# Stick-breaking attention with additive masks on TensorE and a regrouped order on ScalarE

## The chip, the cores and the metric

One core of a Trainium2 chip runs the whole program. The metric is device time in microseconds; 0.2% of it is 3.9 us.

## What is computed

One inference step of a decoder with two layers, for a prompt of 256 tokens and a group of 8 x 8 sample tokens, all in float32. Layer 0: causal pooling and forgetting attention, cross-attention, a dense SwiGLU. Layer 1: a convolution module and stick-breaking attention, cross-attention, a mixture of 8 experts. The change is in the stick-breaking attention:

```python
def stick_breaking_attention(q, k, v, q_pos, k_pos):
    scale = HEAD_DIM ** -0.5

    def block(qb, pb):
        z = jnp.einsum('bqhd,bkhd->bhqk', qb, k, preferred_element_type=jnp.float32) * scale
        mask = k_pos[None, :] < pb[:, None]
        log_not = jnp.where(mask, jax.nn.log_sigmoid(-z), 0.0)
        csum = jnp.cumsum(log_not, axis=-1)
        log_a = jax.nn.log_sigmoid(z) + csum[..., -1:] - csum
        a = jnp.where(mask, jnp.exp(log_a), 0.0)
        return jnp.einsum('bhqk,bkhd->bqhd', a.astype(v.dtype), v)
    ...
```

## The kernel before

Five instruction streams (TensorE, ScalarE, VectorE, GpSimd, SyncE for loads) are written out by hand, each in a fixed order; semaphores join them. TensorE writes into 8 PSUM banks taken in rotation: `open_bank` (L508) waits until the last reader of a bank's former content has counted up `free[b]`. So what TensorE does next can depend on a reader of something opened 8 banks ago, and everything behind it on TensorE waits too.

Layer 1's attention treats 8 prompt heads and then 4 groups of samples. A prompt head has 128 x 384 scores in one bank (`stick_scores`, L642). ScalarE turns them into log(1 + exp(-|z|)) with Abs, Exp and Ln (`log1p`, L1913), VectorE makes softplus and log-sigmoid from that (L2510, L2512: the second frees the scores' bank), masks the former on the diagonal blocks (L2515), sums it along the keys with a scan (L2521), adds (L2527); ScalarE takes the exponential with the row's total as bias (`weights`, L1926), VectorE masks again (`finish`, L2534), TensorE transposes the weights (L698), ScalarE copies the transposes out, together with the cached keys of that head's turn and, for an odd head, the pair's output (`head_out`, L1829: PT, big, h in the trace), TensorE multiplies by the values (L707, L708). Exp and Ln lie in different table sets, and a change between them has an ACT_TABLE_LOAD.

The order on TensorE (`self_attention`, L796): scores of heads 0 to 3, the LayerNorm's mean (L657) and variance (L663) for the convolution module, then for each head: scores of heads 4 and 5 ahead of head 0's transposes, of heads 6 and 7 ahead of head 2's; the head's transposes, one transpose of cached keys (L639), the head's values. The mean and the variance take part in the same rotation. The banks around it, in the order in which they are opened:

```
convolution state, prompt 1, samples 2; scores 0 to 3: 5, 6, 7, 0; mean 1; variance 2; scores 4: 3, 5: 4
head 0: transposes 5, keys 6; output pair 0: 7; head 1: 0, keys 1; spread of the norm 2; scores 6: 3, 7: 4
head 2: 5, keys 6; output 1: 7; head 3: 0, keys 1; head 4: 2, keys 3; output 2: 4; head 5: 5, keys 6
head 6: 7, keys 0; output 3: 1; head 7: 2, keys 3; sample scores 0: 4, 1: 5
```

The order on ScalarE (L1935 to L1960): `log1p` of pair 0, the copies of the convolution state (`state_out`), the squares for the variance (L1938), `log1p` of pair 1, then for each pair: weights, `log1p` two pairs ahead, copies of both heads; behind the last pair the SiLU of the convolution (L1949). VectorE (L2536 to L2561): the centring (L2828), log weights of pair 0, variance, log weights of pair 1, then for each pair: second mask, log weights two pairs ahead, key copies, and once the scaling of the convolution (L2559).

The samples come in two halves of two groups. TensorE makes their scores (L722, L734), transposes cached keys for the other half (first half only), does a part of the output projection (L544), and then transposes the groups' weights (L766) and multiplies by the cached values (L778). ScalarE does Abs, Exp, Ln for one group after the other (`stick_before`), VectorE L2482 to L2488 for each, ScalarE the exponential (L1910), VectorE the second mask (L2494). SyncE issues loads in order: keys of the second half, each when the buffer's former keys are transposed (L1280), then a wait for the SiLU, then the first half's values (L1304).

## Time and profile before

| | us |
|---|---|
| median of 3 runs | 1945.5 |
| lowest, highest | 1944.2, 1948.27 |
| the profiled execution | 1949.97 |
| its span in the trace | 1948.1 |

The page of the profile gives, over the span, TensorE busy 93%, VectorE 65%, ScalarE 55%; the expert layers take the second half. The stick-breaking attention lies between 705 and 833 us. Below, lines of a timeline give the start and the duration of an instruction, or of several of one kind merged, the engine, the line of the code, what it writes and reads, and in brackets the engine's idle time ahead of it with what ended that. PE is TensorE (in records: one float32 product counts as two), ACT is ScalarE, DVE is VectorE, SP is SyncE. PEclk is the granted clock of TensorE, 1.00 being 2.4 GHz.

### The profile page before, as it was taken

How to read it: one execution, taken by the hardware profiler on the slowest of the kernel's cores; microseconds unless marked ns; L12 is line 12 of the kernel's file. 1: busy time of each engine (PE TensorE's matmuls, PEld its weight loads, DVE VectorE, ACT ScalarE, POOL GpSimd, SP SyncE). 2: the span in 40 equal slices, each digit the busy share in tenths (PEclk: the TensorE clock that was granted, in tenths of full speed). 3: DMA queues.
4: the chain of work that ended last, by engine and by line, in shares of the span. 5: the costliest groups of instructions: out<-in, count | busy, mean ns of one | idle time of the engine just before them, and what ended most of it. 6: DMA issues, size and time to landing. Idle time of an engine off the chain costs nothing.

```text
span 1948.1 us, 23753 instructions
## 1 busy us (share of the span) xinstructions
PE 1820.1 (93%) x8733; PEld 1427.6 (73%) x8733; DVE 1269.4 (65%) x1223; ACT 1065.6 (55%) x1054; POOL 172.1 (9%) x169
## 2 busy tenths in 40 slices
PE   7988988899998977997799999999999999999997
PEld 5776434899997965435488888888888888888784
DVE  5533133544436774223398888988989989889795
ACT  4433113423215447313287777777787777877663
POOL 4320010000002840010100000000000000000010
PEclk9989999899998987999799999999999999999999
DMA  9442316554425532414499999999999999999993
GB/s 304 158 155 60 119 65 223 157 170 131 151 98 192 205 125 69 133 69 162 152 356 386 367 393 368 388 385 370 392 367 390 381 372 389 358 397 368 384 373 140
DMA packets 236737, 497.88 MB, mean 256 GB/s; under 512 B 14994, under 2 KB 46882, under 8 KB 236653
## 3 DMA queue, kind: packets, MB, share of 16 engines
q1 hardware_dynamic: 223629, 479.11, 68.4%
q0 software_dynamic: 4544, 13.57, 2.0%
q10 hardware_dynamic: 8496, 4.33, 0.8%
q8 instruction: 39, 0.64, 0.1%
q14 instruction: 29, 0.24, 0.0%
HBM read 480.46 MB, written 17.35 MB: 256 GB/s over the span
## 4 chain that ended last, share of the span: by engine, by line
PE 52%; DMA 2%; DVE 2%; issue 1%; ACT 1%; POOL 0%; DVEq 0%; SPq 0%; ACTq 0%; POOLq 0%
PE bank L1144 44%; PE bank L544 4%; DMA big<-in_we_down 1%; PE bank L1203 1%; DMA small_ring<-in_we_down 1%; PE bank L1116 0%; PE bank L639 0%; DVE small_ring_r L2943 0%; DVE big_r L2943 0%; PE bank L1154 0%; PE bank L1181 0%; PE bank L907 0%; ACT big_r L1717 0%; ACT small_ring_r L1717 0%; PE bank L778 0%
## 5 line engine op out<-in xcount | busy, mean ns | idle before, releaser
L1717 ACT ACTIVATE big_r<-small_ring 128x2048 fp32r<-128x2048 f32 x240 | 456.2, 1916 | 135.8 <-DMA small_ring<-in_we_up 45.6
L2943 DVE TENSOR_TENSOR small_ring_r<-small_ring,big_r 128x2048 fp32r<-128x2048 f32 x192 | 436.6, 2288 | 36.4 <-ACT big_r L1717 34.1
L1144 PE MATMUL bank<-big_r,hT_r 128*128 128x512 f32 x1024 | 384.0, 393 | 1.6 <-DVE kM_r L2949 1.6
L1144 PE MATMUL bank<-small_ring_r,hT_r 128*128 128x512 f32 x768 | 300.9, 392 | 0.0
L1144 PE MATMUL bank<-big_r,kM_r 128*128 128x512 f32 x704 | 274.1, 389 | 0.0
L2943 DVE TENSOR_TENSOR big_r<-big,small_ring_r 128x2048 fp32r<-128x2048 f32 x96 | 219.3, 2290 | 38.6 <-ACT small_ring_r L1717 38.6
L1144 PEld LDWEIGHTS bank<-big_r,hT_r 128*128 128x128 f32 x1024 | 192.3, 188 | 41.1 <-issue 1.8
L1717 ACT ACTIVATE small_ring_r<-big 128x2048 fp32r<-128x2048 f32 x96 | 183.4, 1916 | 50.2 <-DMA big<-in_we_up 27.1
L1144 PEld LDWEIGHTS bank<-small_ring_r,hT_r 128*128 128x128 f32 x768 | 144.2, 188 | 29.9
L1144 PEld LDWEIGHTS bank<-big_r,kM_r 128*128 128x128 f32 x704 | 132.3, 188 | 26.5
L1717 ACT ACTIVATE big_r<-big 128x2048 fp32r<-128x2048 f32 x59 | 113.2, 1919 | 43.5 <-DMA big<-in_we_down 13.6
L2943 DVE TENSOR_TENSOR big_r<-big,big_r 128x2048 fp32r<-128x2048 f32 x48 | 109.9, 2290 | 34.9 <-ACT big_r L1717 34.9
L544 PE MATMUL bank<-small_ring,h 128*128 128x512 f32 (+1 forms) x288 | 127.8, 595 | 2.9 <-ACT h L1717 2.9
L1144 PE MATMUL bank<-big_r,PT_r 128*128 128x512 f32 x416 | 112.6, 389 | 0.8 <-DVE PT_r L2964 0.8
L1019 PE MATMUL bank<-hT_r,big_r 128*128 128x320 f32 x352 | 109.8, 312 | 2.6 <-DVE v_r L2700 2.6
L1019 PE MATMUL bank<-hT_r,small_ring_r 128*128 128x320 f32 x352 | 109.4, 311 | 0.0
L544 PEld LDWEIGHTS bank<-small_ring,h 128*128 128x128 f32 (+1 forms) x288 | 48.0, 172 | 71.5 <-issue 71.4
L1144 PE MATMUL bank<-big_r,kN_r 128*128 128x512 f32 x352 | 97.9, 401 | 1.6 <-DVE kN_r L2964 1.5
L1144 PE MATMUL bank<-small_ring_r,PT_r 128*128 128x512 f32 x352 | 98.1, 389 | 0.1
L2708 DVE TENSOR_TENSOR L<-S,bank 128x320 f32<-128x320 f32 x22 | 10.7, 487 | 130.8 <-PE bank L1019 130.8
L2403 DVE TENSOR_TENSOR x<-x,bank 128x512 f32<-128x512 f32 (+1 forms) x24 | 16.4, 685 | 116.2 <-PE bank L544 116.2
L1144 PEld LDWEIGHTS bank<-big_r,PT_r 128*128 128x128 f32 x416 | 78.0, 188 | 17.4 <-DVE PT_r L2964 1.2
(400 smaller groups left out, 2902.5 us busy)
## 6 DMA issues: line engine op xcount, KB each, us to landing
small_ring<-in_we_gate SPq DMA_DIRECT2D x80, 1024.0 KB, 6.1
small_ring<-in_we_up SPq DMA_DIRECT2D x64, 1024.0 KB, 5.7
big<-in_we_down SPq DMA_DIRECT2D x64, 1024.0 KB, 5.8
big<-in_we_up SPq DMA_DIRECT2D x48, 1024.0 KB, 6.6
small_ring<-in_we_down SPq DMA_DIRECT2D x48, 1024.0 KB, 5.6
big<-in_we_gate SPq DMA_DIRECT2D x32, 1024.0 KB, 5.2
small_ring<-in_w_gate SPq DMA_DIRECT2D x11, 1024.0 KB, 5.4
small_ring<-in_w_up SPq DMA_DIRECT2D x11, 1024.0 KB, 7.9
```

The lines of the kernel that those rows point to most:

```text
L544: ins = mm(bank[b][0:ROWS[t], 0:cols], xT[:, k, t0:t0 + ROWS[t]], w[:, k, col0:col0 + cols], start=k == 0, stop=k == nk - 1)
L1019: ins = mm(bank[bk][:, 0:T], w[wa][:, m, k, f2 * P:(f2 + 1) * P], ffn_x[:, k, :] if xa == 0 else ffn_xlo[k // 4][:, k % 4, :], start=k == ...
L1144: ins = mm(dst, x_hi_lo[xa][kk], wcols, start=(m < 2 or j == 0) and kk == 0 and (xa, wa) == (0, 0), stop=(m < 2 or j == STAGES - 1) and kk ...
L1203: ins = tr(bank[b][:, c * P:(c + 1) * P], moe_hid[j % 2][:, c * P:(c + 1) * P], ident)
L1717: return A(out, in_, ACT.Copy)
L2403: V.tensor_tensor(xs, xs, bank[b][0:ROWS[t], :], ALU.add).then_inc(free[b], 1)
L2708: V.tensor_tensor(ffn_hid[f2], ffn_s[f2], bank[FFN_UP][:, 0:T], ALU.mult).then_inc(ffn_h, 1)
L2943: V.tensor_tensor(low[i % PRING], raw[i % PRING], high[i % PRING].bitcast(F32), ALU.subtract) \
```

## The change

The 0/1 masks become tables of 0 and -1e30, and TensorE adds them to the scores by a product with the identity: two of 128 columns for a prompt head, one of 64 for a sample group. Both of VectorE's masks go, on heads and groups, and TensorE waits for ScalarE's exponential in place of VectorE's second mask. On ScalarE `log1p` is split into `small_exp` (Abs, Exp) and `log1p` (Ln) over lists of heads, with four heads at first, ahead of the convolution state's copies; behind a pair's weights come its copies, and the next heads' logarithms come later. `stick_before` treats both groups together.

```diff
@@ -101,10 +101,11 @@
...
-        "strict": (j < i).astype(np.float32),
+        "stick_mask": np.where(j < i, 0, NEG).astype(np.float32),
...
-        "new_strict": np.concatenate([(o & (ns[None, :] < rs)) for o in own], 1).astype(np.float32),
+        "new_stick": np.concatenate([np.where(o & (ns[None, :] < rs), 0, NEG) for o in own], 1)
+                       .astype(np.float32),
...
@@ -643,8 +644,9 @@
                 c = hd // 2
                 b = open_bank("s", 1, hd)
                 for qt in range(2):
-                    ins = mm(bank[b][:, qt * P:(2 * qt + 1) * P], qz[:, c, hd % 2, qt * P:(qt + 1) * P],
-                             kN[:, c, 0:(qt + 1) * P], start=True, stop=True)
+                    mm(bank[b][:, qt * P:(2 * qt + 1) * P], qz[:, c, hd % 2, qt * P:(qt + 1) * P],
+                       kN[:, c, 0:(qt + 1) * P], start=True, stop=False)
+                    ins = mm(bank[b][:, 2 * qt * P:(2 * qt + 1) * P], ident, C("stick_mask"), start=False, stop=True)
                 ins.then_inc(full[b], 1)
 
             def layernorm_sums():
@@ -691,7 +693,7 @@
             def prompt_values(l, hd, between):
                 probs = Pr[hd % 2] if l == 0 else stick_P[hd % 4]
                 for qt in range(2):
-                    pe.wait_ge(*(at("probs", 0, "p", hd, qt) if l == 0 else at("probs", 1, "p", hd)))
+                    pe.wait_ge(*(at("probs", 0, "p", hd, qt) if l == 0 else at("stick_exp", hd)))
                     if qt == 0:
                         b = open_bank("pt", l, hd)
                     for kt in range(qt + 1):
@@ -731,7 +733,9 @@
                         mm(old[b2], ln1_t[0:NSAMP, g * P + 64 * b2:g * P + 64 * b2 + 64],
                            view(C("ones")[0:NSAMP], 0, [[0, 2], [1, P]]), start=False, stop=True)
                 for c in range(NCH):
-                    ins = mm(new, q[:, g, c, :], kN[:, c, SEQ:T], start=c == 0, stop=l == 1 and c == 3)
+                    mm(new, q[:, g, c, :], kN[:, c, SEQ:T], start=c == 0, stop=False)
+                if l == 1:
+                    ins = mm(new, ident, C("new_stick", g * NSAMP, NSAMP), start=False, stop=True)
                 if l == 0:
                     mm(new, ln1_t[0:NSAMP, g * P:(g + 1) * P], C("ones", 0, NSAMP)[0:NSAMP],
                        start=False, stop=False)
@@ -760,7 +764,7 @@
                 for t, half in ((0, 0),) if hf == 0 else ((0, 1),):
                     out_tile(l, t, half)
                 for g in gs:
-                    pe.wait_ge(*at("probs", l, "s", g))
+                    pe.wait_ge(*(at("probs", 0, "s", g) if l == 0 else at("stick_exp", "s", g)))
                     b = open_bank("pts", l, g)
                     for kt in range(2):
                         tr(bank[b][:, kt * P:(kt + 1) * P], Pr[g % 2][:, kt * P:(kt + 1) * P], ident)
@@ -1896,29 +1900,36 @@
                     ahead(0, hf, 0)
                     sample_out(0, hf)
 
-            def stick_before(i, bkey, ukey, n, dst):
-
-                b = take(*bkey)
-                A(dst, bank[b][:, 0:n], ACT.Abs).then_inc(*sets("abs", *ukey))
-                act.wait_ge(*at("abs", *ukey))
-                A(dst, dst, ACT.Exp, scale=-1.0).then_inc(*sets("exp_abs", *ukey))
-                act.wait_ge(*at("exp_abs", *ukey))
-                A(L[i % 2][:, 0:n], dst, ACT.Ln, bias=1.0).then_inc(*sets("log1p", *ukey))
+            def stick_before(gs):
+
+                for g in gs:
+                    k, n = ("pt", NH - 2 + g) if g < 2 else ("pts", g - 2)
+                    b2, use2 = banks.of(k, 1, n)
+                    act.wait_ge(full[b2], use2)
+                    b = take("ss", 1, g)
+                    A(Pr[g % 2][:, 0:T], bank[b][:, 0:T], ACT.Abs).then_inc(*sets("abs", "s", g))
+                for g in gs:
+                    act.wait_ge(*at("abs", "s", g))
+                    A(Pr[g % 2][:, 0:T], Pr[g % 2][:, 0:T], ACT.Exp, scale=-1.0).then_inc(*sets("exp_abs", "s", g))
+                for g in gs:
+                    act.wait_ge(*at("exp_abs", "s", g))
+                    A(L[g % 2][:, 0:T], Pr[g % 2][:, 0:T], ACT.Ln, bias=1.0).then_inc(*sets("log1p", "s", g))
 
             def stick_exp(i, ukey, n, dst):
                 act.wait_ge(*at("log_a", *ukey))
                 A(dst, L[i % 2][:, 0:n], ACT.Exp, bias=a_nm[i % 4][:, 0:1]).then_inc(*sets("stick_exp", *ukey))
 
             def stick_attention():
-                def log1p(pair):
-
-                    heads = (2 * pair, 2 * pair + 1)
+                def small_exp(heads):
+
                     for hd in heads:
                         b = take("s", 1, hd)
                         A(stick_S[hd % 4], bank[b][:, 0:3 * P], ACT.Abs).then_inc(*sets("abs", hd))
                     for hd in heads:
                         act.wait_ge(*at("abs", hd))
                         A(stick_S[hd % 4], stick_S[hd % 4], ACT.Exp, scale=-1.0).then_inc(*sets("exp_abs", hd))
+
+                def log1p(heads):
                     for hd in heads:
                         act.wait_ge(*at("exp_abs", hd))
                         A(stick_L[hd % 4], stick_S[hd % 4], ACT.Ln, bias=1.0).then_inc(*sets("log1p", hd))
@@ -1932,28 +1943,33 @@
                                     bias=a_nm[hd % 4][:, qt:qt + 1])
                         ins.then_inc(*sets("stick_exp", hd))
 
-                log1p(0)
+                small_exp(range(4))
+                log1p(range(4))
                 state_out("cst")
                 act.wait_ge(*at("cent"))
                 A(squares, conv, ACT.Square).then_inc(*sets("cent_sq"))
-                log1p(1)
-                for pair in range(NH // 2):
-                    weights(pair)
-                    if pair + 2 < NH // 2:
-                        log1p(pair + 2)
-                    head_out(1, 2 * pair)
-                    head_out(1, 2 * pair + 1)
-                    if pair == 3:
-                        act.wait_ge(*at("scaled"))
-                        for c in range(NCH):
-                            A(yT[:, c, :], conv[:, c, :], ACT.Silu, bias=chan[:, 3, c:c + 1],
-                              scale=chan[:, 2, c:c + 1]).then_inc(*sets("y_mix", c))
+                weights(0)
+                head_out(1, 0)
+                head_out(1, 1)
+                weights(1)
+                small_exp((4, 5))
+                log1p((4, 5))
+                head_out(1, 2)
+                head_out(1, 3)
+                small_exp((6, 7))
+                weights(2)
+                log1p((6, 7))
+                head_out(1, 4)
+                head_out(1, 5)
+                weights(3)
+                head_out(1, 6)
+                head_out(1, 7)
+                act.wait_ge(*at("scaled"))
+                for c in range(NCH):
+                    A(yT[:, c, :], conv[:, c, :], ACT.Silu, bias=chan[:, 3, c:c + 1],
+                      scale=chan[:, 2, c:c + 1]).then_inc(*sets("y_mix", c))
                 for hf in range(2):
-                    for g in (2 * hf, 2 * hf + 1):
-                        k, n = ("pt", NH - 2 + g) if g < 2 else ("pts", g - 2)
-                        b2, use2 = banks.of(k, 1, n)
-                        act.wait_ge(full[b2], use2)
-                        stick_before(g, ("ss", 1, g), ("s", g), T, Pr[g % 2][:, 0:T])
+                    stick_before((2 * hf, 2 * hf + 1))
                     for g in (2 * hf, 2 * hf + 1):
                         stick_exp(g, ("s", g), T, Pr[g % 2][:, 0:T])
                     ahead(2, hf, 0)
@@ -2474,32 +2490,19 @@
                         freed(banks.of("ss", 0, g)[0])
                     attention_residuals(0, hf)
 
-            def stick(i, bkey, ukey, n, probs, masked, mask):
+            def stick(i, bkey, ukey, n, probs):
 
                 b, use = banks.of(*bkey)
                 dve.wait_ge(*at("log1p", *ukey))
                 Sn, Ln = S[i % 2][:, 0:n], L[i % 2][:, 0:n]
                 step(V.scalar_tensor_tensor(Sn, bank[b][:, 0:n], 0.0, Ln, ALU.max, ALU.add))
-                m = Sn[:, masked:n]
                 V.scalar_tensor_tensor(Ln, bank[b][:, 0:n], 0.0, Ln, ALU.min, ALU.subtract).then_inc(free[b], 1)
-                step(V.tensor_tensor(m, m, mask, ALU.mult))
                 step(V.tensor_tensor_scan(probs, Sn, Sn, 0.0, ALU.add, ALU.bypass))
                 step(V.tensor_tensor(Ln, Ln, probs, ALU.add))
                 V.tensor_scalar(a_nm[i % 4][:, 0:1], probs[:, n - 1:n], -1.0, None, ALU.mult) \
                     .then_inc(*sets("log_a", *ukey))
 
-            def stick_finish(ukey, probs, masked, mask, key):
-                dve.wait_ge(*at("stick_exp", *ukey))
-                m = probs[:, masked:]
-                V.tensor_tensor(m, m, mask, ALU.mult).then_inc(*sets("probs", 1, *key))
-
             def stick_attention():
-                strict2 = view(C("strict"), 0, [[0, 2], [1, P]])
-
-                def diagonal(a384):
-
-                    return view(a384, 0, [[2 * P, 2], [1, P]])
-
                 def log_weights(pair):
 
                     heads = (2 * pair, 2 * pair + 1)
@@ -2511,13 +2514,9 @@
                         dve.wait_ge(*at("softplus", hd))
                         V.scalar_tensor_tensor(Ln, z, 0.0, Ln, ALU.min, ALU.subtract).then_inc(free[b], 1)
                     for hd in heads:
-                        m = diagonal(stick_S[hd % 4])
-                        V.tensor_tensor(m, m, strict2, ALU.mult).then_inc(*sets("masked", hd))
-                    for hd in heads:
                         if hd >= 4:
                             take("pt", 1, hd - 4)
-                        dve.wait_ge(*at("masked", hd))
-
+                        dve.wait_ge(*at("softplus", hd))
                         V.tensor_tensor_scan(stick_P[hd % 4], stick_S[hd % 4], stick_S[hd % 4], 0.0,
                                              ALU.add, ALU.bypass).then_inc(*sets("summed", hd))
                     for hd in heads:
@@ -2526,12 +2525,6 @@
                                         ALU.mult)
                         V.tensor_tensor(stick_L[hd % 4], stick_L[hd % 4], stick_P[hd % 4], ALU.add) \
                             .then_inc(*sets("log_a", hd))
-
-                def finish(pair):
-                    for hd in (2 * pair, 2 * pair + 1):
-                        dve.wait_ge(*at("stick_exp", hd))
-                        m = diagonal(stick_P[hd % 4])
-                        V.tensor_tensor(m, m, strict2, ALU.mult).then_inc(*sets("probs", 1, "p", hd))
 
                 log_weights(0)
                 for u in (UNIT["k", 1, 1], UNIT["k", 1, 2]):
@@ -2550,7 +2543,6 @@
                     ins = V.tensor_scalar(S_t[0:r, t * P:t * P + r], ident[0:r, 0:r], ln_rs[0:r, t:t + 1], None, ALU.mult)
                 ins.then_inc(*sets("ln_diag"))
                 for pair in range(NH // 2):
-                    finish(pair)
                     if pair + 2 < NH // 2:
                         log_weights(pair + 2)
                     keys_out(2, 0, [2 * pair, 2 * pair + 1])
@@ -2562,9 +2554,7 @@
                 for hf in range(2):
                     gs = (2 * hf, 2 * hf + 1)
                     for g in gs:
-                        stick(g, ("ss", 1, g), ("s", g), T, Pr[g % 2][:, 0:T], PAST, C("new_strict", g * NSAMP, NSAMP))
-                    for g in gs:
-                        stick_finish(("s", g), Pr[g % 2][:, 0:T], PAST, C("new_strict", g * NSAMP, NSAMP), ("s", g))
+                        stick(g, ("ss", 1, g), ("s", g), T, Pr[g % 2][:, 0:T])
                     attention_residuals(1, hf)
 
             def cross_attention(l):
```

## Rows read from the trace of the kernel before

**Rows 1.** windows, expert layers: us, busy of each engine (instructions), clock, DMA share, GB/s

```profile
1000.00:1100.00 100.00, 100.00 (x458) 82.70 (x457) 87.99 (x49) 75.35 (x53) 0.00 (x0) 1.00 1.03 376
```

**Rows 2.** timeline, TensorE to head 0: start, us, engine, line, out<-in, instructions, idle before

```profile
705.53 2.86 PE L646 MATMUL bank<-kN,qz 128*128 128x128 f32 x16
713.60 3.83 PE L657 MATMUL bank<-big,consts 128*128 128x320 f32 x8 [5.21 <-DVEq L2826]
720.37 4.52 PE L663 MATMUL bank<-consts,big 128*128 128x1 f32 x24 [2.94 <-ACT big L1938]
724.83 2.93 PE L646 MATMUL bank<-kN,qz 128*128 128x128 f32 x8
732.10 0.90 PE L698 MATMUL bank<-consts,Pr 128*128 128x128 f32 x3 [4.34 <-DVE Pr L2534]
```

**Rows 3.** timeline of SyncE's queue: the value loads

```profile
777.24 26.93 SPq L1304 DMA_DIRECT2D big<-in_cache_sb_v  x16
```

**Rows 4.** timeline, TensorE in the sample part

```profile
787.82 3.40 PE L778 MATMUL bank<-big,PT 128*64 128x512 f32 x8 [3.24 <-issue]
...
801.75 1.10 PE L734 MATMUL bank<-kN,big 128*128 128x64 f32 x8
...
810.62 0.44 PE L766 MATMUL bank<-consts,Pr 128*128 128x128 f32 x2 [0.17 <-DVE Pr L2494]
```

**Rows 5.** timeline, VectorE in the prompt heads

```profile
744.80 0.56 DVE L2510 SCALAR_TENSOR_TENSOR hT<-bank,big 128x384 f32<-128x384 f32 x1 [3.12 <-ACT big L1924]
745.39 0.56 DVE L2512 SCALAR_TENSOR_TENSOR big<-bank,big 128x384 f32<-128x384 f32 x1
...
760.13 0.42 DVE L2534 TENSOR_TENSOR hT<-hT,consts 128x256 f32<-128x256 f32 x1 [1.70 <-ACT hT L1930]
```

**Rows 6.** windows, the stretch of the variance: columns as in rows 1

```profile
720.30:724.80 4.50, 4.43 (x24) 4.41 (x24) 4.43 (x10) 4.44 (x8) 0.00 (x0) 0.50 0.00 0
```

**Rows 7.** timeline, ScalarE from head 0 to the first weights

```profile
707.62 1.28 ACT L1921 ACT_TABLE_LOAD   x1
708.92 0.94 ACT L1921 ACTIVATE hT<-hT 128x384 f32<-128x384 f32 x2
...
712.01 1.05 ACT L1717 ACTIVATE PT<-bank 128x512 f32<-128x512 f32 x2
...
726.89 1.49 ACT L1930 ACTIVATE Pr<-big,ast 128x128 f32<-128x128 f32 x4
```

**Rows 8.** timeline, TensorE at head 6's scores and at two heads' values

```profile
738.35 1.58 PE L646 MATMUL bank<-kN,qz 128*128 128x128 f32 x8
...
745.61 1.22 PE L707 MATMUL bank<-PT,v 128*128 128x256 f32 x2 [3.58 <-ACT PT L1717]
...
754.70 1.21 PE L707 MATMUL bank<-PT,v 128*128 128x256 f32 x2
```

**Rows 9.** timeline, ScalarE between the pairs

```profile
737.64 0.77 ACT L1717 ACTIVATE h<-bank 64x256 f32<-64x256 f32 x2 [1.25 <-PE bank L708]
...
739.73 1.49 ACT L1930 ACTIVATE hT<-big,ast 128x128 f32<-128x128 f32 x4
...
745.09 0.47 ACT L1717 ACTIVATE PT<-bank 128x384 f32<-128x384 f32 x1
...
750.16 0.77 ACT L1717 ACTIVATE h<-bank 64x256 f32<-64x256 f32 x2 [1.74 <-PE bank L708]
```

**Rows 10.** timeline, ScalarE in the samples' second half

```profile
802.96 0.44 ACT L1902 ACTIVATE Pr<-bank 128x320 f32<-128x320 f32 x1 [0.19 <-PE bank L734]
...
809.75 0.56 ACT L1910 ACTIVATE Pr<-L,ast 128x320 f32<-128x320 f32 x1 [0.91 <-DVE ast L2488]
```

**Rows 11.** timeline, VectorE in the samples' second half

```profile
802.80 0.49 DVE L2482 SCALAR_TENSOR_TENSOR S<-bank,L 128x320 f32<-128x320 f32 x1 [6.08 <-ACT L L1906]
...
803.73 0.21 DVE L2485 TENSOR_TENSOR S<-S,consts 128x64 f32<-128x64 f32 x1
...
805.37 0.15 DVE L2488 TENSOR_SCALAR ast<-Pr 128x1 f32<-128x1 f32 x1
```

## The prediction

> **What bounds the kernel now.** I read the stretches first, to see whether a delay in layer 1's attention reaches the end. In the expert layers TensorE is busy for all of every stretch [rows 1], so whatever the attention loses or gains is still there at the end: time saved or lost at about 700 to 833 us counts one for one. Then I read the order in time of TensorE, ScalarE and VectorE in that part. TensorE stands still between the heads: after heads 0 to 3's scores until the mean of the LayerNorm, after heads 4 and 5's scores until head 0's transposes [rows 2]. ScalarE is the chain there: absolute values, exponentials, table loads, logarithms, exponentials, copies. In the sample part the owners change. In its first half TensorE waits 3.24 us for the cached values, whose loads SyncE issues only from 777.24 us on, behind the last key loads; in its second half TensorE runs through and waits 0.17 us for the last weights [rows 3, 4]. So two questions decide: which PSUM banks come free later in the new order of ScalarE, and what of the saved table loads lies where TensorE waits for ScalarE.
>
> **Constants and masks.** The two mask tables keep their widths. VectorE loses 16 multiplications on prompt heads and 8 on sample groups. The one behind the exponential is on the path: 0.42 us and a hop, about 0.5 us a pair [rows 5]; the one before the scan lies beside ScalarE's work except in the samples (step 5). Their gains are in the steps below. TensorE gains two 128-column products a head: a head's scores are three such blocks and took 2.86/4 = 0.72 us at full clock, 0.24 a block [rows 2]; heads 4 and 5 took 2.93 us together, 0.49 a block, where the granted clock was 0.50, its level of 1.2 GHz [rows 2, 6]. The mask therefore costs 0.48 to 0.98 us a head. On samples a product of 64 columns took 1.10/4 = 0.275 us (eight records are four products) [rows 4], four of them are added, two in each half.
>
> **Step 1, heads 0 to 3: the mean's bank.** ScalarE used to do heads 0 and 1, then the two copies of the convolution state at 712.01 us, then wait for the LayerNorm [rows 7]. Now four heads come first. Their scores arrive every 0.72 + 0.48 = 1.2 us, the last at about 710.5, its absolute value ends at 710.95. Then one load (1.30 from its start to the next), four exponentials (4 x 0.47), a load, four logarithms as long: 6.3 us, 717.3 [rows 7]. Only then come the state copies, and the LayerNorm's mean is opened in bank 1, which the first of them frees: 717.85 instead of 713.60, +4.25 [rows 2]. Mean, centring, squares and variance follow as they did. Heads 4 and 5's scores follow on TensorE, with 4 x 0.49 = 1.95 of masks at the low clock: 724.89 + 4.25 + 2.93 + 1.95 gives 734.0, and with up to 0.4 for the mean's products, which were partly at full clock, 734.4. Head 0's transposes stood at 732.10 [rows 2]. VectorE's masking and the queue in front of it no longer hold them: pair 0's weights ended at 728.38 [rows 7], and with 4.25 they are there by 732.6. But TensorE does: +2.3. Queued behind the state copies are also GpSimd's state stores; they end by 724, well before the copy of head 0's transposes that needs their buffer.
>
> **Step 2, heads 2 and 3: the bank of head 4's scores.** Head 6's scores go into bank 3, head 4's, and head 7's into head 5's. VectorE frees bank 3 behind head 4's logarithm. That logarithm used to come before the copies of pair 0, and bank 3 was free when TensorE asked for it at 738.35 [rows 8]. Now it comes behind weights of pair 1. The copies of pair 0 end at 738.41 + 2.3 = 740.7 [rows 9]. The load that stood ahead of weights (1) goes, and the same operations as before follow them, for heads 4 and 5 instead of 6 and 7: from the start of weights (1) to VectorE's start behind the first logarithm is 744.80 - 739.73 = 5.07 us, 745.8; VectorE's two steps end 1.15 later: 746.9 [rows 5, 9]. TensorE waits there, with head 2's transposes behind it. Heads 6 and 7 then take 1.58 + 0.96 = 2.5 us at full clock or 2.93 + 1.95 = 4.9 at the low one [rows 2, 8]. TensorE has by then been idle for 6 us; before the 2.93 it had been busy with small products after an idle stretch and stood at 0.50 [rows 6]. I take the middle, 3.7: 750.6. Transposes (0.9) and their copy (0.5) put head 2's values at 752.05 instead of 745.61 [rows 8]: +6.4, between +5.2 and +7.6. ScalarE waits for this.
>
> **Step 3, heads 4 and 5: the banks of 6 and 7.** The copies of pair 1 end at 750.93 + 6.4 = 757.35 [rows 9]. Ahead of weights (2) now come two absolute values, a load and two exponentials (0.87, as a sample group's 0.44 each, + 1.30 + 0.94, 3.1 us) [rows 7, 10], while before one load did (1.30); then weights (1.49), then a load and the logarithm of head 6 (1.76): 763.7. VectorE's four steps for the pair are 2 x 1.1 = 2.2 us [rows 5]: head 7's bank is free at 765.9. Head 4's values are opened in that bank, 765.95 instead of 754.70 [rows 8]: +11.25. VectorE's key copies and the scaling for the SiLU stand behind the same wait for the logarithms; their banks are asked for later still.
>
> **Step 4, heads 6 and 7.** Nothing new before them, and VectorE's masking falls away: +11.25 - 0.5 = +10.75 when the sample scores begin.
>
> **Step 5, samples.** First half: two masks, +0.55. ScalarE saves two loads here, but the pair's weights are ready ahead of TensorE, which then waits for the values; their loads are behind key loads that wait for transposes behind the scores. So the gain is nothing and the 0.55 is passed on. If that DMA were not late, 3.24 us of cover would be gone and up to that much would be won by whichever comes earlier. Second half: the absolute value of the second group (802.96) comes 0.55 later and the first group's exponential now waits for it. 803.5 + 0.44 + two exponentials 0.94 + a load 1.28 + logarithm 0.47 is 806.65; VectorE then does both groups in a row, before 802.80 to 805.52, 2.72 us each, less 0.21 for the mask: 811.65; exponential 0.56 and hop: 812.3 instead of 810.62, +1.7 [rows 4, 10, 11]. Before, the first group's VectorE work lay under the second's loads. The two loads saved are less than that.
>
> **Sum.** 10.75 + 0.55 + 1.7 = 13.0; where the clock recovers in between, heads 2 and 3 win back about 0.6: **+12.4 us**. The profiled execution had a span of 1948.1 us in 1949.97; with the change 1962.4. It was 4.5 us above the median of the runs, 1945.5, and the difference is carried to that: **1957.9**.
>
> **A rule against the trace.** A load of ScalarE's tables takes 1.283 us and the next exponential starts 1.30 us after the load did [rows 7]; six fewer of them are 7.7 us. The Trainium skill, in "ScalarE: Activation LUTs", section "What ACT_TABLE_LOAD costs", adds a drain of 1380 ns to each and counts 2.66 us a switch. By that the six are worth 16 us; the trace does not agree here, there is no gap for a drain.
>
> **The rivals.** (a) *ScalarE alone sets the pace, the banks do not hold.* If banks 1 and 3 come free in time, head 0 is at 729.5 (-2.6); pair 0's copies end at 735.8, weights (1), pair 2's steps and logarithms end at 741.3, where the copy of head 2's transposes stood at 745.09 (-3.8) [rows 9]. But the 3.1 + 1.49 + 2.2 us ahead of pair 2's copies used to be 1.29 + 1.49 and a wait: -0.1 at head 4, -0.65 at the samples. With 0.55 and 1.7 that is +1.6: 1947.1. It decides if head 6's scores can start before VectorE has read head 4's. Against it stands the order in the code: no later bank is asked for. (b) *Faster: each load's removal is worth more than its row.* If every one of four saved loads on the path gave 1.4 us beyond its row (a restart that the rows hide in the neighbours), (a) would turn into -4: 1941.5. It needs the banks not to hold as well, and rows in which an activation next to a load is longer than elsewhere; the pair of exponentials right behind a load takes 0.94, what 384 columns took for the others too. By the skill's price, 2.66, this is the case that would follow. (c) *The change does less than it says:* the compiler may place loads other than where functions change; if the loads stay, steps 2 and 5 get 1.3 us longer each: 1960.5.
>
> **How the numbers follow.** Forecast 0.78, with a range of its own from 1954 (full clock everywhere: 1.2 less at heads 6 and 7, 1.0 less for the masks of 4 and 5, and the same again in the step after) to 1961. (a) 0.10, (b) 0.05, (c) 0.07. The range of 8 in 10 is 1952 to 1962.5. 0.2%, 3.9 us, is about what a measurement of this kernel can tell from no change. Slower 0.86 (forecast, (c) and the slow edge of (a)), within 0.2% 0.09, faster 0.05.
>
> **What the changed profile would show.** The mean's products start at about 718 behind the state copy, not behind VectorE. The scores of head 6 start at about 747, 6 us after the products before them, released by VectorE's second step of head 4; if they start at 740, step 2 is wrong and (a) holds. The values of head 4 wait for VectorE's head 7 at 766. The sample scores begin at 776 to 777. TensorE still waits for the cached values; its last sample weights come from ScalarE 1 to 2 us late. From the output projection on, all is shifted by one constant. What would make me wrong: a bank freed earlier than I read, or a clock that stays at either level throughout.

## The result and the profile after

| | us |
|---|---|
| before, median of 5 runs | 1948.26 (1944.2 to 1952.36) |
| changed, median of 5 runs | 1960.21 (1956.71 to 1962.69) |
| ratio | 1.0052, 95% interval 1.0032 to 1.0072 |
| profiled execution of the changed kernel, span | 1962.69, 1960.9 |

The changed kernel is slower by 0.3 to 0.7%. The page after, its first lines:

```profile
span 1960.9 us, 23803 instructions
...
PE 1827.2 (93%) x8773; PEld 1436.2 (73%) x8773; DVE 1262.3 (64%) x1199; ACT 1057.9 (54%) x1048; POOL 177.4 (9%) x169
...
PEclk9989999899998987999799999999999999999999
```

VectorE and ScalarE are less busy than before (1269.4 and 1065.6 us there) and TensorE is 7.1 us busier (1820.1 there), and the time is longer. So what was taken off VectorE and ScalarE was not what the end waited for. Whether the added products or the moved work cost the time, the page can't say; the experiments below can.

Two executions do not start this part at the same moment (705.53 before, 708.26 after, and 702.6 to 709.4 over all kernels below, with the same code ahead of it; the same kernel taken twice gave 708.26 and 706.09). So I read all that follows from the first score product, in one number, **the stretch**: from head 0's first score product to the start of the output projection's last part (the 128x64 products). It is 127.4 us before (832.96 - 705.53) and 138.9 after: **+11.5 us**. Its end, before and after:

```profile
832.96 13.92 PE L544 MATMUL bank<-small_ring,h 128*64 128x512 f32 x32 [0.88 <-ACT h L1717]
```
```profile
847.17 13.92 PE L545 MATMUL bank<-small_ring,h 128*64 128x512 f32 x32 [0.88 <-ACT h L1721]
```

Span less stretch is 1820.7 before and 1822.0 after, so the rest of the kernel passes the delay on.

Where TensorE stands still in the changed kernel; columns as in [rows 2], its engine's idle time and what ended it in brackets. Line numbers are the changed kernel's: L647 scores, L649 their masks, L659 the mean, L700 transposes of the weights, L640 cached keys, L709 values, L724 the samples' scores.

```profile
708.26 0.46 PE L647 MATMUL bank<-kN,qz 128*128 128x128 f32 x2
...
720.20 4.61 PE L659 MATMUL bank<-big,consts 128*128 128x320 f32 x8 [7.30 <-ACT PT L1721]
...
732.20 0.79 PE L647 MATMUL bank<-kN,qz 128*128 128x128 f32 x2
...
736.47 0.49 PE L700 MATMUL bank<-consts,Pr 128*128 128x128 f32 x3
...
740.13 0.97 PE L673 MATMUL bank<-S,consts 128*128 128x128 f32 x6
747.40 0.80 PE L647 MATMUL bank<-kN,qz 128*128 128x128 f32 x2 [6.30 <-DVE big L2515]
...
751.83 0.85 PE L700 MATMUL bank<-consts,hT 128*128 128x128 f32 x3
...
753.32 0.67 PE L709 MATMUL bank<-PT,v 128*128 128x256 f32 x2
...
760.73 0.90 PE L700 MATMUL bank<-consts,Pr 128*128 128x128 f32 x3 [4.69 <-ACT Pr L1941]
764.54 1.09 PE L640 MATMUL bank<-consts,big 128*128 128x128 f32 x4 [2.90 <-DVE big L2515]
765.60 1.19 PE L709 MATMUL bank<-PT,v 128*128 128x256 f32 x2
...
773.05 0.55 PE L700 MATMUL bank<-consts,hT 128*128 128x128 f32 x3 [2.97 <-ACT hT L1941]
...
778.38 1.95 PE L724 MATMUL bank<-big 128*64 128x256 f32 x16 [0.28 <-DVE big L2441]
```

The mean's products (L659) wait for ScalarE's state copy, where before it was VectorE's convolution [rows 2]. Head 6's scores (L647 at 747.40) wait 6.30 us for VectorE's L2515, which reads head 4's scores for the last time. Head 4's key transposes (L640 at 764.54) wait 2.90 us for the same line on head 6's scores. In the kernel before TensorE went through these two without a wait ([rows 8] has the scores at 738.35; the keys and the samples' scores are here):

```profile
753.94 0.96 PE L639 MATMUL bank<-consts,big 128*128 128x128 f32 x4
...
765.72 1.95 PE L722 MATMUL bank<-big 128*64 128x256 f32 x16
```

ScalarE beside it, in the changed kernel:

```profile
717.82 1.76 ACT L1935 ACTIVATE big<-hT 128x384 f32<-128x384 f32 x4
719.48 1.05 ACT L1721 ACTIVATE PT<-bank 128x512 f32<-128x512 f32 x2
...
740.33 0.77 ACT L1721 ACTIVATE h<-bank 64x256 f32<-64x256 f32 x2 [1.01 <-PE bank L710]
741.12 1.49 ACT L1941 ACTIVATE hT<-big,ast 128x128 f32<-128x128 f32 x4
...
745.64 0.94 ACT L1935 ACTIVATE big<-hT 128x384 f32<-128x384 f32 x2
752.71 0.49 ACT L1721 ACTIVATE PT<-bank 128x384 f32<-128x384 f32 x1 [6.14 <-PE bank L700]
...
759.90 1.48 ACT L1941 ACTIVATE Pr<-big,ast 128x128 f32<-128x128 f32 x4
...
762.68 0.94 ACT L1935 ACTIVATE big<-hT 128x384 f32<-128x384 f32 x2
...
770.12 0.77 ACT L1721 ACTIVATE h<-bank 64x256 f32<-64x256 f32 x2 [1.73 <-PE bank L710]
770.90 1.28 ACT L1941 ACT_TABLE_LOAD   x1
772.20 1.49 ACT L1941 ACTIVATE hT<-big,ast 128x128 f32<-128x128 f32 x4
```

The logarithms of heads 4 and 5 (L1935 at 745.64) are behind the weights of pair 1 now, and ScalarE then waits 6.14 us for TensorE, which waited for these logarithms: the wait for the bank (a **hold**, below) costs both.

### The profile page after: what moved, and what is told of

It reads as the page before. It is cut to its first block, busy times and chain, and to the rows that moved or that the text cites. A ratio compares the mean times of both kernels' runs of the same rounds, so it can differ in the third digit from the quotient of the medians.

```text
span 1960.9 us, 23803 instructions
## 1 busy us (share of the span) xinstructions
PE 1827.2 (93%) x8773; PEld 1436.2 (73%) x8773; DVE 1262.3 (64%) x1199; ACT 1057.9 (54%) x1048; POOL 177.4 (9%) x169
## 4 chain that ended last, share of the span: by engine, by line
PE 87%; DVE 5%; ACT 3%; DMA 3%; issue 2%; POOL 1%; SPq 0%; DVEq 0%; ACTq 0%; POOLq 0%
PE bank L1148 45%; PE bank L545 8%; PE bank L1023 8%; PE bank L579 5%; PE bank L578 4%; PE bank L1043 3%; DMA big<-in_we_down 1%; PE bank L640 1%; PE bank L1207 1%; PE bank L782 1%; PE bank L724 1%; DMA small_ring<-in_w_ck 1%; PE bank L1038 1%; PE bank L1040 1%; PE bank L709 0%
## 5 line engine op out<-in xcount | busy, mean ns | idle before, releaser
L1148 PEld LDWEIGHTS bank<-big_r,kM_r 128*128 128x128 f32 x704 | 132.8, 189 | 26.7
```

Of the source, the lines that this page charges most:

```text
L1148: ins = mm(dst, x_hi_lo[xa][kk], wcols, start=(m < 2 or j == 0) and kk == 0 and (xa, wa) == (0, 0), stop=(m < 2 or j == STAGES - 1) and kk ...
```

## Experiments

Every stretch is from one profiled execution of its kernel. Their repeat: the kernel of `masks_only` gave 124.3 and 124.2 us, the changed kernel 138.9 and 139.4. Ratios are whole times against the kernel before, with their 95% interval. These are 0.2 to 0.5% wide, 5 to 9 us, so differences of a few us between two variants are shown by the stretch alone. The stretch's difference from 127.4 us, as a share of the time, lies in the interval of every ratio but one: `logs_early` would be 1.0020 by its stretch and has 1.0024 at the least.

### masks_only

```diff
 (changed kernel, ScalarE's order as before: heads, state copies and samples; the heads' part shown)
-                small_exp(range(4))
-                log1p(range(4))
+                log1p(0)
                 state_out("cst")
...
-                weights(0)
...
+                log1p(1)
+                for pair in range(NH // 2):
+                    weights(pair)
+                    if pair + 2 < NH // 2:
+                        log1p(pair + 2)
+                    head_out(1, 2 * pair)
+                    head_out(1, 2 * pair + 1)
```

> The changed kernel with ScalarE's whole order put back as it was before (heads, state copies, samples); the masks stay on TensorE. I read the stretch from head 0's first score product to the start of the last part of the output projection (128x64): 127.4 us in the kernel before, 138.9 in the changed one. Theory (the new order holds TensorE at three banks): the holds go, and the masks alone are a gain: 2.6 us at head 0, 0.45 at each later pair, less 1.1 for the sample masks, so 124.5 (123 to 126), 3 us faster than before, ratio about 0.9985. Rival (what costs is TensorE's 20 added products, 16 of 0.22 to 0.43 us and 4 of 0.27): 132 to 135, slower than before.

Measured: stretch **124.3 us**, ratio to the kernel before 0.9991 (0.9979 to 1.0003). Its interval ends below that of the changed kernel (1.0032 to 1.0072), so the masks on TensorE alone do not make the kernel slower, and the loss comes with the order. But the 3.1 us did not come where I said:

```profile
707.12 0.46 PE L647 MATMUL bank<-kN,qz 128*128 128x128 f32 x2
...
730.89 0.85 PE L700 MATMUL bank<-consts,Pr 128*128 128x128 f32 x3
...
735.12 1.14 PE L709 MATMUL bank<-PT,v 128*128 128x256 f32 x2 [2.84 <-ACT PT L1721]
...
747.19 1.22 PE L709 MATMUL bank<-PT,v 128*128 128x256 f32 x2 [4.04 <-ACT PT L1721]
...
754.67 0.55 PE L700 MATMUL bank<-consts,Pr 128*128 128x128 f32 x3 [2.97 <-ACT Pr L1934]
...
761.52 0.55 PE L700 MATMUL bank<-consts,hT 128*128 128x128 f32 x3 [1.68 <-ACT hT L1934]
...
831.42 13.92 PE L545 MATMUL bank<-small_ring,h 128*64 128x512 f32 x32 [0.88 <-ACT h L1721]
```

Head 0's transposes stand at 730.89, 23.8 us into the stretch against 26.6 before, as expected; its values wait 2.84 us for ScalarE's copy, which is behind the steps of heads 4 and 5, and come at 28.0 against 28.1. The gain is 0.7 us by head 6's transposes (54.4 against 55.1) and 1.9 at the samples' scores (58.3 against 60.2): head 6's values ran at the higher clock (0.70 us for L709, 1.16 before). The samples' masks take 0.5 of it back, and about 1.5 us is the clock's in the value products: see the last section. The total was right by luck, by two errors that cancel: the gain that I expected at head 0 did not come, and one of the clock that I had not counted did. The interval of the ratio includes no change, so faster than before is not shown by the whole time.

### order_only

The kernel before with ScalarE's order of the change, heads and samples; both masks stay on VectorE.

> The kernel before with ScalarE's new order alone; both masks stay on VectorE, none on TensorE. Theory: all three holds are there, and VectorE's second mask of a pair now also stands behind its wait for the next logarithms, so the stretch is 142 us (140 to 145), longer than with masks and order together (138.9). Rival (TensorE's products are the price, the order is not): 127 to 131.

Measured: stretch **154.4 us**, ratio 1.0142 (1.0119 to 1.0164). The direction is the theory's, the size is not (140 to 145 expected):

```profile
718.61 4.56 PE L657 MATMUL bank<-big,consts 128*128 128x320 f32 x8 [7.30 <-ACT PT L1717]
...
750.69 2.93 PE L646 MATMUL bank<-kN,qz 128*128 128x128 f32 x8 [6.30 <-DVE big L2524]
757.75 0.90 PE L698 MATMUL bank<-consts,hT 128*128 128x128 f32 x3 [4.13 <-DVE hT L2546]
...
777.58 0.90 PE L698 MATMUL bank<-consts,Pr 128*128 128x128 f32 x3 [13.83 <-DVE Pr L2546]
```

The hold at head 6's scores is the same 6.30 us. Head 4's transposes wait 13.83 us, where they wait 4.69 in the changed kernel, for VectorE's second mask of pair 2 (L2546 there), since in VectorE's own list that mask is behind its wait for the logarithms of heads 6 and 7, which in ScalarE's new order come only behind the weights of pair 2. I had put all that the second masks add at about 3 us (142 against 138.9); it is 15.4. So the change's two halves belong together: the order needs the masks off VectorE, or it costs 26.9 us instead of 11.5.

### state_first

```diff
+                state_out("cst")
                 small_exp(range(4))
                 log1p(range(4))
-                state_out("cst")
```

> The changed kernel with the two state copies ahead of the four heads' absolute values instead of behind their logarithms. Theory: the mean's products start when the convolution is ready, 3.9 us earlier, and all of it is passed on, because TensorE is what head 0 waits for: stretch 135.0 us instead of 138.9. Rival (the mean's delay is covered by the later wait at head 6's scores): 138.9, no change, since ScalarE's chain up to head 4's logarithm would not move.

Measured: stretch **132.8 us**, 6.1 less, ratio 1.0043 (1.0024 to 1.0062). The mean's products start 8.08 us into the stretch (11.94 in the changed kernel, 8.07 before), and head 6's scores at 35.0 (39.1): both 3.9 to 4.1 earlier, so the mean's delay is passed on in full. The other 2 us, which make it better than the 135.0 expected, come later, a piece at a time: 1.0 by head 4's transposes (47.4 against 52.5), 0.6 by head 6's (59.2 against 64.8), 0.5 to the end. With the first two TensorE runs at the higher clock for longer: the scores of heads 6 and 7 take 3.9 us instead of 4.4, and L709 of head 5 takes 0.75 instead of 1.15. That these are the whole of the pieces I did not show. The holds at head 6's scores (6.30 us) and head 4's keys (2.90) are unchanged. The ratio's interval overlaps that of the changed kernel; the stretch carries this result.

### logs_early

```diff
                 weights(0)
+                small_exp((4, 5))
+                log1p((4, 5))
                 head_out(1, 0)
                 head_out(1, 1)
                 weights(1)
-                small_exp((4, 5))
-                log1p((4, 5))
```

> The changed kernel with the steps for heads 4 and 5 (absolute value, exponential, logarithm) moved ahead of the copies of heads 0 and 1, where they were before; all else as changed. Theory: TensorE no longer waits 6.3 us for the bank of head 4's scores, but the copies of pair 0 start about 3.6 us later; net -3.9 at head 2's values, and the exponentials for heads 6 and 7 need no load then (-1.3): stretch 133.7 us (132 to 135.5) instead of 138.9. Rival (ScalarE is the bound and has the same work in any order, the bank does not matter): 138 to 139.

Measured: stretch **131.4 us**, 7.5 less, ratio 1.0036 (1.0024 to 1.0048). No wait at head 6's scores is left, and in its place 3.26 us at head 0's values:

```profile
740.43 1.22 PE L709 MATMUL bank<-PT,v 128*128 128x256 f32 x2 [3.26 <-ACT PT L1721]
...
755.73 0.55 PE L700 MATMUL bank<-consts,Pr 128*128 128x128 f32 x3 [3.26 <-ACT Pr L1941]
759.52 1.09 PE L640 MATMUL bank<-consts,big 128*128 128x128 f32 x4 [3.25 <-DVE big L2515]
```

Head 2's values stand at 41.7 us (45.1), 3.4 earlier, where 3.9 was expected, and head 4's transposes at 47.7 (52.5), 4.8 earlier. By the samples' scores it is 6.1, part of it with L709 of head 5 at the higher clock (0.69 us, 1.15 in the changed kernel). The samples' value products ran at the higher clock too (1.94 us for eight, 3.42 in the changed kernel), the other 1.5 us. Without that the result would lie in the range expected (132 to 135.5); it is 0.6 below. The hold for head 6's bank is still there (3.25 us at L640). The rival, 138 to 139, is out.

### late_on_masks

The kernel of `masks_only` with one move, so that the cause stands alone:

```diff
-                    if pair + 2 < NH // 2:
-                        log1p(pair + 2)
+                    if pair == 1:
+                        log1p(2)
+                        log1p(3)
                     head_out(1, 2 * pair)
```

> The kernel of masks_only (masks on TensorE, ScalarE's old order; stretch 124.3 us) with one move: the steps of heads 4 to 7 stand behind the weights of pair 1, not each pair's steps two pairs ahead. Theory: TensorE waits at head 6's scores until VectorE has read head 4's, about 5 us after its other work ended, and the copy of head 2's transposes comes 6 us later: 130.3 (129 to 132.5). Rival (the order is free as long as ScalarE is busy): 124 to 125.

Measured: stretch **128.1 us**, 3.8 more than `masks_only` and 0.9 below the range expected; ratio 1.0008 (0.9995 to 1.0021). Both kernels have 19 table loads in the stretch, so it is the place of the work that differs and not its amount. TensorE's wait at head 6's scores appears with the size it has in the changed kernel, and by the same releaser:

```profile
744.60 0.80 PE L647 MATMUL bank<-kN,qz 128*128 128x128 f32 x2 [6.30 <-DVE big L2504]
...
754.16 0.70 PE L709 MATMUL bank<-PT,v 128*128 128x256 f32 x2 [4.69 <-ACT PT L1721]
```

The copies of pair 0 end 4.0 us earlier than in `masks_only` (28.9 against 32.9 us into the stretch), since no logarithms are ahead of them, and still the copy of head 2's transposes comes 4.7 us later (44.2 against 39.5). I had 6. The rival's 124 to 125 is out by the stretch; the intervals of the two ratios (0.9979 to 1.0003 for `masks_only`) overlap a little.

### samples_old

The changed kernel with the samples' groups one after the other.

> The changed kernel with the samples' two groups treated one after the other as before (four table loads more). Theory: the first half stays as it is, TensorE waits for the cached values; the second half wins back the 1.3 us wait at its second group: stretch 137.5 us instead of 138.9. Rival (a saved table load is worth its 1.28 us, or 2.66 us with the drain that the Trainium skill's page counts): 141 to 144.

Measured: stretch **137.8 us**, ratio 1.0064 (1.0047 to 1.0081). From the sample scores on it is 67.7 us against 68.8 (69.2 in the repeat of the changed kernel): 1.1 us less with four table loads more. TensorE's wait of 1.29 us ahead of the last sample weights is gone. Batching the groups saves ScalarE time and does not bring the end nearer: the first group's work on VectorE used to lie under the second's loads. The rival's 141 to 144 is out: a load saved here gains neither 1.28 nor 2.66 us. The whole times do not tell the two kernels apart.

### mask_twice

A second product per block, which adds zeros.

> The changed kernel with a second product per prompt score block, which adds zeros: 16 more products of 128 columns. Theory: 0.22 us each at full clock and 0.43 at the low one; those of heads 0 to 3 delay the mean's bank, those of heads 4 to 7 stand where TensorE is late: +5 us, stretch 144 (142 to 145). Rival (masks run in TensorE's idle time and cost nothing): 139 to 139.5.

Measured: stretch **143.1 us**, +4.2 on the changed kernel, ratio 1.0077 (1.0054 to 1.0099). The mean starts 1.8 us later, head 6's scores 3.3, head 4's transposes 4.6. So in the changed kernel a further product per block stands where TensorE is late and is paid for. In `masks_only` the stretch shows no cost of the prompt heads' masks and 0.5 us for the samples' in the first half; a second product was not tried there.

### lookahead and vector_copy

`lookahead` is `masks_only` with the exponentials of two pairs joined and each logarithm ahead of the copies.

> The kernel of masks_only with another order on ScalarE: exponentials of heads 4 and 5 between the weights of pairs 0 and 1, those of 6 and 7 ahead of weights (2), weights (3) ahead of the copies of head 4; each logarithm ahead of the copies, so no bank is held. Theory: two loads fewer and copies that find their transposes ready, 1.5 us less than masks_only: 122.8 (121.5 to 124.5), 4.6 us faster than before, ratio 0.9976. Rival (copies begin later because more stands ahead of them, and nothing is won): 125 to 127.

Measured: stretch **127.4 us**, ratio 0.9996 (0.9982 to 1.0009). The rival (125 to 127) is right. My count of two loads fewer was wrong: joined one way and split the other, the heads have nine loads in both kernels. No bank is held, and it is 3.1 us longer than `masks_only`, since TensorE waits 4.25, 6.07 and 3.41 us for copies of transposes behind all that was put ahead of them. So the copies are what the heads need from ScalarE, and VectorE has time there:

```diff
 ScalarE, head_out:
-                b = take("pt", l, hd)
...
-                copy(PT[hd % 2][:, 0:3 * P], bank[b][:, 0:3 * P]).then_inc(free[b], 1)
+                if not (l == 1 and hd in (0, 2)):
+                    b = take("pt", l, hd)
+                    copy(PT[hd % 2][:, 0:3 * P], bank[b][:, 0:3 * P]).then_inc(free[b], 1)
 VectorE, ahead of log_weights(pair + 2) for pairs 0 and 1:
+                        if pair == 0:
+                            dve.wait_ge(*at("state_out", 1))
+                        else:
+                            take("o", 1, 0)
+                        b = take("pt", 1, 2 * pair)
+                        V.tensor_copy(PT[0][:, 0:3 * P], bank[b][:, 0:3 * P]).then_inc(free[b], 1)
```

> The kernel of masks_only with the copies of head 0's and head 2's transposes on VectorE, which stands idle there, instead of ScalarE, which reaches them only behind two pairs' logarithms (TensorE waits 2.84 and 4.04 us for them in masks_only). Theory: head 0's values start at once, -2.6 us; head 2's gain that and up to 1.5 us more, bounded by ScalarE's next copies; stretch 120 us (118 to 122) instead of 124.3, ratio to the kernel before 0.996. Rival (ScalarE's logarithms set the pace, and the copies only shift the wait to heads 1 and 3): 123 to 124.5.

Measured: stretch **121.0 us** (823.60 - 702.59), in the range expected, ratio 0.9957 (0.9943 to 0.9971): faster than both kernels.

```profile
728.61 0.70 PE L709 MATMUL bank<-PT,v 128*128 128x256 f32 x2 [0.95 <-DVE PT L2541]
...
731.04 0.70 PE L709 MATMUL bank<-PT,v 128*128 128x256 f32 x2 [0.74 <-ACT PT L1721]
...
737.54 0.70 PE L709 MATMUL bank<-PT,v 128*128 128x256 f32 x2 [1.61 <-DVE PT L2541]
...
740.45 0.70 PE L709 MATMUL bank<-PT,v 128*128 128x256 f32 x2 [1.23 <-ACT PT L1721]
```

Heads 0 to 3's values wait 0.95, 0.74, 1.61 and 1.23 us, and all four run at the higher clock (0.70 us; 1.22 for head 2 in `masks_only`). By the start of the samples' value products the kernel is 4.8 us ahead of `masks_only`; there the clock's costly form (last section) comes back, 3.44 us for the first eight against 1.94, and 3.3 are left. The stretch accounts for 6.4 of the about 8.4 us that the ratio gives; the rest lies in other parts, which vary by as much between executions (span less stretch is 1821.5 and 1819.2 us in the two traces of `masks_only`'s kernel).

### masks_again and after_again

> The same kernel as masks_only once more, to see how far one profiled execution's stretch repeats. If the clock's fall in the samples' first half is set by the order of the work, the output projection's products take 8.8 us and the first value products 1.9 us again and the stretch is 124.3 within 0.3; if it is chance, 7.1 and 3.4 us, and 125.8.

> The changed kernel once more, for the same purpose: 138.9 within 0.3 with the value products at 3.4 us, or 137.4 with them at 1.9 us.

Measured: `masks_again` 124.2 with 8.80 and 1.94 us, `after_again` 139.4 with the value products at 3.61, 0.5 us above the first and not within the 0.3 expected. Each form of the clock's fall came again with its kernel, in one repeat of each.

## Why the prediction was right, step by step

All shifts within the stretch, in us:

| step | forecast | trace |
|---|---|---|
| 1, the mean's products | +4.25 | +3.9 |
| 1, head 0's transposes | +2.3 | +1.6 |
| 2, head 2's values | +6.4 (5.2 to 7.6) | +5.0 |
| 3, head 4's values | +11.25 | +8.2 |
| 4, sample scores | +10.75 | +9.9 |
| 5, first half's values | +11.3 | +10.3 |
| 5, last weights of the samples | +13.0 | +11.5 |
| end of the stretch | +12.4 | +11.5 |

The kernel before has the clock's costly form in the samples too (3.40 us [rows 4]), so the +11.5 holds no difference from that.

The mechanism holds at each of its three banks, with the releasers named (the state copy, L2515 on head 4, L2515 on head 6). The third shows at head 4's key transposes, one opening ahead of the values for which I had named it. `state_first` takes away the first hold alone, `logs_early` the second, and `late_on_masks` brings the second back alone. The third was never moved by itself; it is there in `logs_early` and gone with the whole order in `masks_only`. One by one, `state_first` (6.1), `logs_early` (7.5) and `samples_old` (1.1) give back 14.7 us of the 14.6 between the changed kernel and `masks_only`; 1.5 of that is the clock's, and the fit is closer than single traces allow.

Rival (a), that the banks do not hold, is out by the waits themselves and by `late_on_masks`, where the same work on ScalarE in another order brings the wait back. Rival (b) needed the banks not to hold, so it falls with (a). Its other half, that a load is worth more than its row, finds nothing in the traces: the next activation starts 1.29 to 1.30 us after a load did wherever it has no wait of its own. Rival (c) did not happen: the table loads in the stretch fell from 19 to 13, as counted.

That the sum came within 0.9 us is in part luck. Up to head 4's values it was 3.1 us too high, and the 0.6 taken off for the clock made good a part of that. Step 4 was then 2.3 too low, and step 5 0.7 too high.

Mis-sized or missed:

- **Step 1** had the mean's products 0.4 us too late and up to 0.4 us longer than before, where they took 0.8 longer (4.61 us against 3.83, the granted clock at 0.50). Heads 4 and 5's scores with their masks took 4.3 us where I had 4.9: a mask's product takes 0.43 us at the low clock and not 0.49, and the clock rose in the last of them (granted 0.57 from 735.3 us on). Together that is +1.6 where I had +2.3.
- **Step 2** took the copies of pair 0 at 738.41 + 2.3. They ended 32.8 us into the stretch, exactly as before. TensorE had been busy for 8 us without a gap by then (variance, scores and masks), and heads 0 and 1 ran at the higher clock (granted 1.00): L709 0.70 us, against 1.16 and 0.87 before. So the 1.6 us were made good, and head 6's scores started 39.1 us into the stretch where I had 41.4, 2.2 us earlier. The scores of heads 6 and 7 took back 0.7 (4.4 us, 747.40 to 751.83, where I had 3.7; the granted clock was 0.50). The two make the difference between +6.4 and +5.0.
- **Step 3** added 4.85 us of hold and got 3.2, for the same reason: heads 2 and 3's values, too, ran at 0.67 and 0.70 us where they had taken 1.22 and 1.16. The hold itself was sized right: from the end of pair 1's copies (756.85) to head 4's values is 8.75 us, and I had 8.6.
- **Step 4** was wrong: I wrote that nothing new stands before heads 6 and 7. The logarithms of that pair are now the last function before weights (3), so a table load of 1.28 us stands there (770.90) that was not there before, where I had gained 0.5. Another 0.7 us is head 5's values at the lower clock (L709 1.15 us and L710 0.64, where they took 0.70 and 0.38). Head 6's transposes stand at +9.7, where head 4's values were at +8.2.
- **Step 5** added 1.6 us where I had 2.25, and its mechanism is right in both halves: the first half's gain is hidden by the values (TensorE waits 3.04 us for them, in the last section's rows, 3.24 before), the second's last weights wait 1.29 us for ScalarE's exponential:

```profile
824.86 0.44 PE L770 MATMUL bank<-consts,Pr 128*128 128x128 f32 x2 [1.29 <-ACT Pr L1920]
```

- **The level** was taken from three runs, 1945.5; over more runs the kernel before stands at 1948 to 1951. The changed kernel's 1960.2 came 2.3 above my 1957.9 although the change itself was smaller than forecast.

## What to carry to other kernels

Where PSUM banks are dealt out in a fixed rotation, moving a reader later moves a wait to whatever opens that bank next, with all that is queued behind it; before regrouping activations by table, write down which bank each step frees and when it is asked for again. Count a saved table load only where another engine waits for ScalarE at that moment: here six saved loads came with +11.5 us, and two copies given to an idle VectorE, with every load kept, took 3.3 us off the kernel with the masks on TensorE. With ScalarE's old order the masks on TensorE brought no loss, since TensorE waited there anyway; where it was late, a second one per block cost 4.2 us.

## What the runs showed of the hardware

**The place of a low-clock stretch decides whether it costs.** In the samples' first half TensorE does a part of the output projection, then waits for the cached values, then multiplies by them. In five of the thirteen traces the projection took 8.8 us and the values followed at the higher clock, in seven 7.1 us and the first eight value products took 3.3 to 3.6 instead of 1.9 (`order_only` has 8.3 and 3.3). The products start at nearly the same moment either way: 12.3 to 12.5 us after the last key transposes in the first form, 12.2 to 12.8 in the second. What they wait for is the values' DMA: the traffic of the core ends 0.4 to 0.5 us ahead of them, at about 800.4 and 787.3 us in the two traces below. So the first form is free and the second costs about 1.5 us. The changed kernel and `masks_again`; the granted clock is 1.00 in the first one's projection and 0.55 in its value products, and 0.50 in the first 3 us of the second one's projection and 1.00 in its values:

```profile
789.15 7.11 PE L545 MATMUL bank<-small_ring,h 128*128 128x512 f32 x16
...
800.83 3.42 PE L782 MATMUL bank<-big,PT 128*64 128x512 f32 x8 [3.04 <-issue]
```
```profile
775.98 8.80 PE L545 MATMUL bank<-small_ring,h 128*128 128x512 f32 x16
...
787.80 1.94 PE L782 MATMUL bank<-big,PT 128*64 128x512 f32 x8 [1.49 <-issue]
```

Two kernels were traced twice, and each showed its own form again; what sets it I did not find out.

**A table load does not wait for the data.** ScalarE's load ahead of weights (0) ran at 727.72, right behind the squares, and the exponential it was for started at 730.96 behind a wait of 1.97 us for VectorE: a load ahead of a wait lies under it.

```profile
726.43 1.27 ACT L1950 ACTIVATE big<-big 128x1280 f32<-128x1280 f32 x1 [5.89 <-DVEq L2820]
727.72 1.28 ACT L1941 ACT_TABLE_LOAD   x1
730.96 1.49 ACT L1941 ACTIVATE Pr<-big,ast 128x128 f32<-128x128 f32 x4 [1.97 <-DVE big L2526]
```

The Trainium skill, "ScalarE: Activation LUTs", section "What ACT_TABLE_LOAD costs", adds a drain of 1380 ns to each load; no run here shows one: the next activation starts 1.29 to 1.30 us after the load did, in all 190 loads of this part in the thirteen traces whose activation has no wait of its own.
